# The Hyena filter network and its spectra moved from layer 1 to layer 0's attention

## The diff under test

The network's small inputs (positions and two weight matrices, 384 columns) are loaded with the constants. Layer 0's query and key projections and modulation products have the network's two layers and the eight tap products between them. The bias and the reduction of the sine's argument go from VectorE to GpSimd, the evacuation of the taps to ScalarE, and windowing and the adding of absolute values to GpSimd. One norm product and eight spectra stand in attention and behind it; VectorE copies each spectrum to a staging buffer, from which it is stored in device memory (2 MB in all), and the reciprocal norm beside it. Layer 1 loads both again. The norm is now applied to the result of the inverse transform, and no longer to each spectrum. Layer 1's own transform matrix is loaded at half its width; the full matrix is loaded in layer 0. Two column steps of the modulation in layer 1 go behind a later group of the input projection.

```diff
+            net = chain(pool, "net_chain")
+            bank_full(pool, "in0", 13)
+            pool.dma_start(window, io["window"]).then_inc(s("window_in"), 16)
+            for n, name in enumerate(("f_b1", "f_b2")):
+                ins = G.tensor_tensor(fbias[:, n:n + 1], col(name), col("freq"), ALU.mult)
+            ins.then_inc(s("net_bias"), 1)
+            bank_full(pool, "in0", 15)
+            pool.dma_start(filter_w, io["filter"][0:64, 0:2048]).then_inc(s("filter_in"), 16)
+            def sine_argument(n):
+                pool.wait_ge(s("net_in"), n + 1)
+                a, k_ = htmp[0:64, 0, :], htmp[0:64, 1, :]
+                part = hid[0:64, n, :]
+                magic, two_pi = 12582912.0, 2 * np.pi
+                c1 = float(np.float32(6.28125))
+                c2 = float(np.float32(round((two_pi - c1) * 2 ** 20) / 2 ** 20))
+                c3 = float(np.float32(two_pi - c1 - c2))
+                net(G.tensor_scalar(k_, a, float(1 / two_pi), magic, ALU.mult, ALU.add))
+                net(G.tensor_scalar(k_, k_, -magic, None, ALU.add))
+                for c in (c1, c2, c3):
+                    net(G.tensor_scalar(part, k_, c, None, ALU.mult))
+                    net(G.tensor_tensor(a, a, part, ALU.subtract))
+                tell(pool, G.tensor_scalar(a, a, 3.1415925, -3.1415925, ALU.min, ALU.max), "sin_in", n + 1)
+            sine_argument(0)
...
+            sine_argument(1)
+            pool.wait_ge(s("window_in"), 16)
+            def add_sizes(n):
+                c = slice(512 * (n % 2), 512 * (n % 2) + 512)
+                pool.wait_ge(s("sizes"), n + 1)
+                if n >= 2:
+                    net(G.tensor_tensor(asum[:, c], asum[:, c], absf[n % 2], ALU.add))
+                    tell(pool, G.memset(fbias[:, 0:1], 0.0), "sizes_added", n + 1)
+                else:
+                    tell(pool, G.tensor_copy(asum[:, c], absf[n % 2]), "sizes_added", n + 1)
+            for n in range(8):
+                t, part = n // 4, n % 4
+                c = slice(512 * (part % 2), 512 * (part % 2) + 512)
+                piece = filt[t][part // 2][:, c]
+                pool.wait_ge(s("filt_out"), n + 1)
+                ins = G.tensor_tensor(piece, piece, window[:, t, c], ALU.mult)
+                if t == 0 and part >= 2:
+                    net(ins)
+                    ins = G.memset(piece[0:1, :], 0.0)
+                ins.then_inc(s("windowed"), 1)
+                if n > 1:
+                    add_sizes(n - 2)
+            bank_full(pool, "headT", 15)
+            pool.dma_start(fdft, io["dft"]).then_inc(s("fdft_in"), 16)
+            for n in (6, 7):
+                add_sizes(n)
+            pool.wait_ge(s("norm_kept"), 1)
+            pool.dma_start(kept_norm, rsum).then_inc(s("norm_stored"), 16)
+            for n in range(8):
+                pool.wait_ge(s("staged"), n + 1)
+                f, h = n % 4, n // 4
+                pool.dma_start(kept[:, D * f + 512 * h:D * f + 512 * h + 512], staged[n % 2]).then_inc(
+                    s("kept%d" % (n % 2)), 16)
...
+            pool.wait_ge(s("norm_stored"), 16)
+            pool.dma_start(rnorm, kept_norm).then_inc(s("norm_in"), 16)
             for n in range(16):
                 weight_lo("in", 1, "in1", n)
+            bank_full(pool, "in1", ig(15))
+            for n in range(2):
+                pool.wait_ge(s("kept%d" % n), 64)
+            pool.dma_start(area(8192, 4 * D), kept).then_inc(s("spectra_in"), 16)
...
+            zpos, w1, w2 = netw[0:33, 0:256], netw[0:33, 256:320], netw[0:64, 320:384]
+            b = bank_free(pe, "hid0", 6)
+            full(mm(b[0:64, 0:T], w1, zpos, start=True, stop=True), 6)
...
-            adaln_jobs("mod0b")
-            adaln_jobs("mod0c")
+            pe.wait_ge(s("hid_ready"), 1)
+            b = bank_free(pe, "hid1", 7)
+            full(mm(b[0:64, 0:T], w2, hid[0:64, 0, :], start=True, stop=True), 7)
+            def filter_taps(first, last):
+                for n in range(first, last):
+                    t, part = n // 4, n % 4
+                    g = GROUPS["filt"][n]
+                    b = bank_free(pe, "filt", g)
+                    full(mm(b, hid[0:64, 1, t * P:(t + 1) * P], filter_w[:, 512 * part:512 * part + 512],
+                            start=True, stop=True), g)
+            adaln_row("mod0b", 0)
+            adaln_row("mod0b", 1)
+            adaln_columns("mod0b", 0)
+            pe.wait_ge(s("filter_in"), 16)
+            pe.wait_ge(s("hid_ready"), 2)
+            filter_taps(0, 2)
+            adaln_row("mod0b", 2)
+            adaln_columns("mod0b", 1)
+            filter_taps(2, 4)
+            adaln_columns("mod0b", 2)
+            adaln_row("mod0c", 0)
+            filter_taps(4, 6)
+            adaln_row("mod0c", 1)
+            adaln_columns("mod0c", 0)
+            filter_taps(6, 8)
+            adaln_columns("mod0c", 1)
...
+            def filter_spectrum(n):
+                f, h = n % 4, n // 4
+                g = GROUPS["filtF"][n]
+                if n == 0:
+                    pe.wait_ge(s("fdft_in"), 16)
+                b = bank_free(pe, "filtF", g)
+                for m, (mat, part) in enumerate(((Fz, 0), (Fb, 1))):
+                    for t in range(TILES):
+                        ins = mm(b, mat[:, t, f * P:(f + 1) * P], filt[t][part][:, 512 * h:512 * h + 512],
+                                 start=m == 0 and t == 0, stop=m == 1 and t == 1)
+                full(ins, g)
             scores(0)
             scores(1)
+            pe.wait_ge(s("sizes_added"), 8)
+            b = bank_free(pe, "norm_f", 7)
+            for h in range(2):
+                ins = mm(b[HALF[h], :], ones[:, 0:LANE], asum[:, 512 * h:512 * h + 512], start=True, stop=True)
+            full(ins, 7)
             for h in range(MLA_HEADS):
                 pe.wait_ge(s("probs"), h + 1)
                 for t in range(TILES):
                     full(ins, 2 + t)
                 if h + 2 < MLA_HEADS:
                     scores(h + 2)
+                filter_spectrum(h)
...
+            filter_spectrum(4)
             pe.wait_ge(s("kk_squares"), 1)
             for m in range(PAIRS):
                 b = bank_free(pe, "knorm", m)
                 full(mm(b[:, 0:T], headones[:], ksum[:, m, :], start=True, stop=True), m)
+            for n in range(5, 8):
+                filter_spectrum(n)
...
-            def filter_sums(h):
-                pe.wait_ge(s("abs_ready"), 4 * h + 4)
-                b = bank_free(pe, "norm_f", 4 + h)
-                for m in range(4):
-                    ins = mm(b, ones[:], absf[:, m, :], start=m == 0, stop=m == 3)
-                full(ins, 4 + h)
             for n in range(16):
                 split_product("in1", ig(n), n, back=n > 0 and n % 4 == 0)
                 if n == 0:
-                    pe.wait_ge(s("filter_in"), 32)
                     b = bank_free(pe, "hsel", 4)
                     for k in range(KD):
                         for t in range(TILES):
                             ins = mm(b[:, k * LANE:(k + 1) * LANE], (xn, xn2)[t][:, k * P:(k + 1) * P],
                                      mine[:, t, 0:LANE], start=t == 0, stop=t == TILES - 1)
                     full(ins, 4)
-                    b = bank_free(pe, "hid", 4)
-                    full(mm(b[0:64, 0:T], w1, zpos, start=True, stop=True), 4)
                 if n == 1:
-                    pe.wait_ge(s("hid_ready"), 1)
-                    b = bank_free(pe, "hid", 5)
-                    full(mm(b[0:64, 0:T], w2, hid[0:64, 0, :], start=True, stop=True), 5)
-                if n == 4:
-                    pe.wait_ge(s("hid_ready"), 2)
-                if 4 <= n < 12:
-                    t, part = (n - 4) // 4, n % 4
-                    g = fg(n - 4)
-                    b = bank_free(pe, "filt", g)
-                    full(mm(b, hid[0:64, 1, t * P:(t + 1) * P], w3[:, 512 * part:512 * part + 512],
-                            start=True, stop=True), g)
-                if n == 14:
-                    filter_sums(0)
...
-            transform("filtF", [(Fz, lambda t, h: filt[:, t, 512 * h:512 * h + 512]),
-                                (Fb, lambda t, h: filt[:, t, D + 512 * h:D + 512 * h + 512])],
-                      [(f, h, 2 * f + h) for f in range(4) for h in range(2)])
...
+            def keep_spectrum(n):
+                g = GROUPS["filtF"][n]
+                b = bank_full(dve, "filtF", g)
+                at_least(dve, "kept%d" % (n % 2), 16 * (n // 2))
+                free(V.tensor_copy(staged[n % 2], b), g)
+                copied(dve, "filtF", g)
+                V.tensor_copy(stat[:, 62:63], ones[:, 0:1]).then_inc(s("staged"), 1)
             row_maxima(0)
             for h in range(MLA_HEADS):
                 if h + 1 < MLA_HEADS:
                     if t < TILES - 1:
                         L(ins)
                 tell(dve, ins, "probs", h + 1)
+                if h == 0:
```

(161 more changed lines are left out.)

22 lines of the change are left out of this document (7 added, 15 removed).

## What the kernel has to compute

```python
def hyena_filters(L, w1, b1, w2, b2, w3, freq):
    ...
    zpos = jnp.concatenate([t_unit, jnp.cos(ang), -jnp.sin(ang)], axis=-1)
    fr = freq.astype(f32)
    hid = jnp.sin(fr * (zpos @ w1.astype(f32) + b1.astype(f32)))
    hid = jnp.sin(fr * (hid @ w2.astype(f32) + b2.astype(f32)))
    filt = hid @ w3.astype(f32)
    ...
    h_f = filt[:, :D_MODEL] * window
    h_b = filt[:, D_MODEL:] * window
    circ = jnp.concatenate([h_f, jnp.zeros((1, D_MODEL), f32), h_b[:0:-1]], axis=0)
    return circ / jnp.sum(jnp.abs(circ), axis=0, keepdims=True)

def hyena_mixer(h, p):
    ...
    u = centred_dwconv3(h @ w_in + b_in, conv_w, conv_b)
    x0, x1, v = jnp.split(u, 3, axis=-1)
    zin = (x1 * v).astype(jnp.float32)
    filt_f = jnp.fft.rfft(hyena_filters(L, f_w1, f_b1, f_w2, f_b2, f_w3, f_freq), axis=0)
    conv = jnp.fft.irfft(jnp.fft.rfft(zin, n=2 * L, axis=1) * filt_f, n=2 * L, axis=1)[:, :L]
    y = conv + zin * bias.astype(jnp.float32)
    return (x0 * y.astype(h.dtype)) @ w_out
```

## The kernel as it stood

| what | value |
|---|---|
| three runs | 1721.18, 1723.41, 1831.92 us (median 1723.41) |
| the profiled execution | 1740.33 us |
| its span on the slowest core, core 4 | 1738.5 us |
| spans of the eight cores | 1708.6 to 1738.5 us |
| PE busy | 1470.9 us (85%) |
| DVE busy | 972.9 us (56%) |
| ACT busy | 364.4 us (21%) |
| POOL busy | 410.1 us (24%) |
| DMA | 385.11 MB, mean 222 GB/s |

### One profiled run, no edit

How to read it: one execution, slowest core, us unless ns; L and a number is a source line. 1 busy time by engine, 2 the same in 40 slices (tenths; PEclk the granted TensorE clock), 3 DMA queues, 4 the chain that set the end, 5 groups by cost and what they waited for, 6 DMA issues and landing times. The chain is left out here.

```text
span 1738.5 us, 31520 instructions; the slowest of 8 cores (1708.6 to 1738.5 us)
## 1 busy us (share of the span) xinstructions
PE 1470.9 (85%) x13057; PEld 1193.4 (69%) x13057; DVE 972.9 (56%) x2475; ACT 364.4 (21%) x978; POOL 410.1 (24%) x374
## 2 busy tenths in 40 slices
PE   4887968987797899998999999998997989656564
PEld 2853447887395899998999999998895844221111
DVE  0846265456359766665666665665744954153343
ACT  2522262222253221110111111110005420210000
POOL 0610001222170201222222222222203500026553
PEclk8885577999998899998999999999997989867878
DMA  9657035000336657998999999998874330549995
GB/s 285 219 193 245 1 103 190 4 4 15 121 146 206 221 198 276 314 331 282 317 328 331 330 329 326 320 332 297 310 248 191 119 147 20 228 145 324 326 337 203
DMA packets 59007, 385.11 MB, mean 222 GB/s; under 512 B 8349, under 2 KB 9246, under 8 KB 43890
## 3 DMA queue, kind: packets, MB, share of 16 engines
q1 hardware_dynamic: 20018, 241.02, 39.3%
q0 software_dynamic: 38848, 142.09, 25.7%
HBM read 382.51 MB, written 0.57 MB: 220 GB/s over the span
## 5 line engine op out<-in xcount | busy, mean ns | idle before, releaser
L1034 PE MATMUL psum<-hT,ring 128*128 128x176 f32 x2048 | 360.1, 323 | 2.4 <-DMA ring<-in_stream 1.6
L1047 PE MATMUL psum<-shared,ring 128*128 128x176 f32 x2048 | 338.3, 317 | 3.5 <-DVE shared L1881 3.5
L1034 PEld LDWEIGHTS psum<-hT,ring 128*128 128x128 f32 x2048 | 320.0, 195 | 3.3 <-issue 2.3
L1047 PEld LDWEIGHTS psum<-shared,ring 128*128 128x128 f32 x2048 | 314.4, 192 | 4.3 <-issue 2.5
L1845 DVE TENSOR_REDUCE arena<-psum 128x128 f32<-128x384 f32 x154 | 85.8, 557 | 191.7 <-PE psum L1003 191.1
L585 POOL DMA_INDIRECT arena<-in_u_rows,shared x80 | 76.5, 957 | 311.3 <-DVE arena L1853 310.3
L585 POOL DMA_INDIRECT arena<-in_v_rows,shared x80 | 76.2, 953 | 204.8 <-DVE shared L1861 164.9
L863 PE MATMUL psum<-arena 64*64 64x64 f32 x3200 | 114.7, 224 | 9.5 <-issue 8.4
L2049 DVE SCALAR_TENSOR_TENSOR arena<-ring,psum 128x1024 f32<-128x1024 f32 x52 | 63.5, 1222 | 103.2 <-DMA ring<-in_u_rows,shared 103.2
L863 PEld LDWEIGHTS psum<-arena 64*64 64x64 f32 x3200 | 109.0, 139 | 13.2 <-issue 11.0
L638 PE MATMUL psum<-ring,condB 128*32 128x512 f32 x384 | 65.6, 825 | 56.1 <-DMA ring<-in_stream 55.8
(11 more groups left out here) (415 smaller groups left out, 2049.9 us busy)
## 6 DMA issues: line engine op xcount, KB each, us to landing
ring<-in_stream SPq DMA_DIRECT2D x111, 2048.0 KB, 12.0
ring<-in_stream SPq DMA_DIRECT2D x2, 1024.0 KB, 5.8
arena<-in_stream SPq DMA_DIRECT2D x1, 2048.0 KB, 11.6
arena<-in_u_rows,shared POOLq DMA_INDIRECT x80, 15.7
arena<-in_v_rows,shared POOLq DMA_INDIRECT x80, 15.9
arena<-in_filter POOLq DMA_DIRECT2D x1, 1216.0 KB, 6.1
x<-in_x SPq DMA_DIRECT2D x1, 1024.0 KB, 20.6
arena<-in_window POOLq DMA_DIRECT2D x1, 1024.0 KB, 12.9
```

The costliest lines, as they stand in the source:

```text
L1034: ins = mm(psum[:, HBANK[n % 2], 0:DENSE], u[:, k * P:(k + 1) * P], hT[:, k, 0:DENSE], start=k == 0, stop=k == KD - 1)
L1047: ins = mm(psum[:, c // 2, DENSE * (c % 2):DENSE * (c % 2 + 1)], v[:, c * P:(c + 1) * P], gw[:, n % 2, :], start=n == 0 and c % 2 == 0, st ...
```

## Expected

The prediction took TensorE's chain to bound layer 1's filter work, VectorE the input projection before it, and TensorE to be nearly full in layer 0's attention; 1723 - 54 + 38 = 1707 us, range 1685 to 1727.

## Timing with the edit

Faster: a run takes 1.1% less time than it did.

| what | before | after |
|---|---|---|
| median of four runs | 1723.61 us | 1704.99 us |
| ratio, 95% interval | | 0.9894 [0.9849, 0.9939] |
| span of the slowest core, profiled execution | 1738.5 us | 1708.5 us |
| median of the eight cores' spans, same execution | 1725.7 us | 1688.1 us |

The kernel is 18.6 us faster, a gain of 1.1%. Executions of this program are at times disturbed, whatever the kernel (one of 1831.92 us before the change); the ratios and comparisons here leave those out. The profiled execution before was a long one, 1740.33 us against a median of 1723.61, so the two spans differ by more than the medians do.

What follows compares the result with a forecast made beforehand.

Steps and rivals of the forecast that it cites:

- 54 gained: Layer 1: removed sums of 6.4 and 3.6 us, spectra 27.7, wait 8.1 and input projection work 8 save about 54 us.
- 38 paid: Layer 0's attention: spectra 14 and 9 us, taps 6, loads 3, hand-overs 4, norm and reciprocal 2 cost 38 us.
- Up to x0's product: Layer 1's start: a sum of 6.4 us, a wait of 8.1 us and some 8 us of input projection work are saved.
- From x0 to the inverse transform: Layer 1 after x0's product: a sum of 3.6 us and 64 instructions of spectra of 27.7 us leave TensorE's chain.
- the new loads of kept spectra should not wait: Layer 1: loads of kept spectra come while DMA is at 0.29 or less, so no cost was put on them.
- Ahead of attention: Layer 0 before the heads: taps cost 6 us, filter and window loads 3 us, GpSimd and ScalarE hand-overs 4 us.
- Attention: Layer 0's head loop: four spectra, partly in gaps, cost 14 us; norm product and VectorE's reciprocal add 2 us.
- The last three spectra: Layer 0 behind attention: the last three spectra delay the LoRA products by 9 us.

## Review

### Why the forecast of 1707 us was right, and which of its terms were not

The main cause of the 18.6 us is layer 1: filter work that stood on its path is gone and takes 44.4 us with it, while the same work in layer 0 costs about 26 us of the slowest core's time. With the early work cut to 16 columns and layer 1 as changed, the kernel took 1692.2 us against 1736.7 of the kernel before on that chip, 44.5 us less; with 32 products of filler put where layer 1's spectra had stood, the kernel took 1.0096 of the time of the kernel before, in place of 0.9894 (0.9893 on the same chip as the filler, with the kept spectra loaded later). The forecast said 54 gained and 38 paid; measured are 44 and about 26. Two terms too high by 10 and 12 us cancelled, by luck: the forecast is closer than its parts.

- **Up to x0's product: right in its sum.** A sum of 6.4 us, a wait of 8.1 for absolute values, and some 8 us from fewer taps, sines and windows in the input projection made 22.5 us. The stretch from layer 0's last PEER products to x0's product went from 110.9 to 88.9 us, 22.0 less. The parts were not measured one by one.
- **From x0 to the inverse transform: the step "the new loads of kept spectra should not wait" failed.** It looked at whether these loads would be late themselves, and not at what they would delay, and it took TensorE's clock there as unchanged. The second sum and the spectra are 3.6 + 27.7 = 31.3 us, but the stretch went only from 62.8 to 40.4 us, 22.4 less. The 2 MB of kept spectra are issued beside the transform matrix, which TensorE needs next; the matrix' 512 KB took 10.4 us to land where 1,024 KB had taken 4.7. On core 0 TensorE waited 3.2 us for it, and then took 7.06 us for a selection that takes 3.75 at full clock. With the kept spectra loaded only when the matrix had landed, it landed in 3.5 us, no core waited for it, and the stretch took 32.4 us, 30.4 less than before the change. Of the 8.0 us between 40.4 and 32.4, 1.6 to 3.4 are the order of the loads; the rest is the clock, 1.00 on all cores in this stretch before the change, and 0.50 in the selection behind the wait on seven of eight cores after it. Other traces of the same layer 1 had that wait and kept full clock on some cores. By the Trainium skill, "DMA: Bandwidth & Descriptors", section "Issuing engines are not separate DMA queues", transfers started from different engines run on the same DMA engines and interleave. By that rule the trace agrees: one load came from SyncE's queue and one from GpSimd's, and the small one took 10.4 us beside the large one and 3.5 us ahead of it.
- **Ahead of attention: mis-sized.** Taps, loads and hand-overs were priced at 6 + 3 + 4 = 13 us; scores began 4.9 us later. With all loads kept and the elementwise and TensorE work cut, the head transposes began at 161.7 us, against 162.2 before the change and 166.8 with it, so no cost of the loads shows. With the tap products alone cut, they began at 167.1 us. Most of what delays them the forecast had given no price. On five of eight cores TensorE waited 5.2 to 6.6 us for VectorE, of whose instructions four took 4.68 to 5.31 us beside GpSimd's windowing and adding in place of 1.80; with GpSimd's work cut to 16 columns they took 1.80 again. On the other three it waited 2.1 to 5.1 us for a ScalarE copy behind the new absolute values.
- **Attention: mis-sized, and the wrong kind of number.** It was to cost 14 us for four spectra and 2 for norm and reciprocal. From scores to the first product behind attention (the norm of RWKV's keys) the kernel before took 54.4 us, the changed one 51.2, and with the early work cut 45.9: 5.3 us for the work. That it got no longer than before goes with TensorE's clock, which had been 0.50 to 0.56 between 180 and 200 us on all cores and was 0.50 to 0.91 after. In an execution of the same early code on another chip the stretch took 59.1 us. At 0.91 and 1.00 the four spectra cost 9.5 us (48.7 and 39.2 us, the shortest cores with them and with them cut to 16 columns). The forecast took the old clock as given and one core as all.
- **The last three spectra: right.** 9 us were forecast ahead of the LoRA products; from the key norm to the first of them it went from 3.4 to 14.2 us, and 4.8 of that remain with the early work cut, so 9.4 us are theirs.
- **Left out: the spread of the cores.** At the first scan the median core is 10.7 us later than before and the slowest 19.6. Useless products put on TensorE in the kernel before, in attention and ahead of it, show the same without the change: median core 1.5 us later, slowest 18.9, time 1.0080 of the kernel before. The forecast summed one core's stretches for a metric that takes the slowest of eight.

By the Trainium skill, "TensorE: Matmul & The Clock Gate", section "HAM oscillation — how this bites in real kernels", waits for DMA between short bursts of matmuls put the engine back to its low clock, and the work behind each wait starts cold. The traces of layer 1 agree in part: 0.58 over 15.1 us with a wait of 3.2 us, and 1.00 over the same instructions on a core without it. But with the early tap products cut one core waited 3.7 us for the matrix and ran the selection at 1.00, in 3.75 us, and with the kept spectra loaded later one core took 7.06 us for it, at 0.50, with no wait for a load ahead of it.

Open is what decides which core gets the high clock, in attention and behind x0's product. The kernel with the early work cut had 0.72 to 0.93 there with hardly more work than the kernel before, at 0.59 to 0.76; so filled gaps are not the whole of it, though filler alone did raise the clock there on six cores, to 0.93 and more.

### What to carry to other kernels

Work that hangs on parameters alone is worth taking off a serial stretch even when the place it goes to is busy: 44 us came off and about 26 were paid. Look also at which engines work side by side in the new place: elementwise work put on an idle GpSimd made VectorE's instructions beside it over twice as long, and TensorE waited for them. When a result is kept in device memory and loaded again, look at which load that TensorE needs next is in flight at the same time, and issue the kept one behind it: that took the wait for the matrix, 1.3 to 3.6 us, off every core, though no gain showed in the kernel's time. Price added work per core and clock, since a stretch that straddles the two clock levels spreads the cores, and the slowest one is the metric.

### What was not expected of the hardware

- A load of 512 KB from one queue took 10.4 us beside a load of 2,048 KB from another, and 3.5 us without it.
- Four VectorE instructions on 128x256 took 4.68 to 5.31 us while GpSimd worked on 128x512 tiles, and 1.80 us while it did not.
- The same 57 instructions behind x0's product took 15.1 us on one core, at a granted clock of 0.58 and with a wait of 3.2 us, and 8.1 us on another, at 1.00 and without it. The wait is not all that decides: in another run of the same layer 1 a core with a wait of 3.7 us was back at 1.00 in the next group of matmuls.
- Products of no use in attention moved the granted clock from 200 to 225 us to 0.93 on one core and to 0.65 on another in the same execution, and the first scans of the eight cores then lay 293.2 - 266.1 = 27.1 us apart, against 274.3 - 267.5 = 6.8 us without them.
